# First loads, the first norm's sum and the first scores of a two-layer hybrid encoder set in another order

## The chip, the core and the metric

One core of a Trainium2 chip runs the whole program. The metric is device time of one execution in microseconds (us), the median of several runs. TensorE multiplies matrices, VectorE (DVE) and ScalarE (ACT) work on tiles of 128 partitions, GpSimd (POOL) does simple arithmetic and can issue DMAs, SyncE (SP) only issues DMAs here. Each engine takes its instructions in order and waits on semaphores.

## The reference

Sequence 512, width 1024, two layers. Of one layer:

```
h   = RMSNorm(x)                    # x * rsqrt(mean(x*x) + eps) * gain
u   = h @ W_in                      # 44 column tiles of 128 and 32 columns of dt
a   = dilated sliding-window attention over q, k, v   (8 heads, QK-norm, shared T5 bias)
s   = bidirectional Mamba-2 scan    # 7-tap conv on x/B/C first
c   = short gated conv
x   = x + concat[a, s, c] @ W_out
x   = x + W_down(SiLU(g) * v),  [g, v] = conv3(RMSNorm(x) @ W_up)
```

The T5 bias is one small table of 32 x 8, expanded once per run to a row of 1024 values for each head and shared by both layers.

## The kernel before

x is held transposed in SBUF as eight tiles of 128 x 512 (`X`). Every fp32 product of the projections is made from three single-pass matmuls: weights and activations are split into a high part (rounded to the matmul's format) and a low part (the rest), and high x high, high x low, low x high are summed (`products`, lines 993 to 997). A **chunk** of weights is 128 x 1024 fp32 (512 KB): eight blocks, one for each tile of x, that make one 128-column output tile. For each chunk SP loads it into one of two slots (`load`, line 285, line 289 in the traces), ScalarE copies it to the high part (`w_high`, line 421, traced as line 423), GpSimd subtracts for the low part (`w_low`, line 331, traced as line 333), and TensorE runs 24 matmuls (`block_of`, line 1011). A slot is loaded again once the low part of the chunk in it is made, so the load of chunk g waits for the low part of chunk g - 2; `w_high` of chunk g waits in ScalarE's order until chunk g - 2 has been used (`high_after`, line 425).

The order of chunks (line 64) is: eight of q and k, dt, four of v, twelve of xbc, then the rest. RMSNorm is applied late: the chunks multiply x times gain (`norm_high` 432, `norm_low` 667 give the high and low part), and each output is scaled by 1/rms afterwards. The sum of squares over the partitions is a matmul with ones (`norm_sum`, 1027, traced as 1029), after which ScalarE makes Ln and Exp (`root`, 441) and VectorE empties the first bank (801).

**Start of the run.** SP issues (lines 269 to 277): constants (448 KB), the first two tiles of x (512 KB), onehot (128 KB), log_count (32 KB) and table for the bias, six tiles of x in three loads, all params (450 KB), then the weights. TensorE makes the bias row (987), VectorE adds log_count (661), and GpSimd's queue stores the row 23 times for each head to a scratch in HBM (373, 736 KB) before its first `w_low`. ScalarE makes `w_high(0)`, then for the first norm eight squares (`norm_square`, 436) that alternate with VectorE's adds (`norm_add`, 673) in two buffers, then the eight high parts (`norm_high`), then `w_high(1)`. VectorE makes the adds and then the low parts. TensorE's first chunk waits for the low parts of x and of the weights, `norm_sum(0)` stands behind chunk 0, and from chunk 1 on a head's QK-norm sum (`qk_sum`, 1039, traced as 1046) stands behind each chunk.

**Lead into attention.** After v, TensorE runs the first xbc chunk whole (line 1220), waits for the normalised q and k, for v's copies (531) and for dt, and makes the scores of units 0 and 1 (`qk`, 1058, traced as 1063). A unit is a head's 128 queries. Then the loop over 32 units puts two or three xbc blocks, the scores two units ahead, and the transposes of the unit's probabilities (`turn`, 1065, traced as 1070) in turn. VectorE scales the xbc bank by 1/rms (`xbc_scale`, 687), takes scores plus bias and their maximum (`at_neg_max`, 719, traced as 726), then makes six taps of the 7-tap conv (`tap`, 693, traced as 705), the maximum of unit 1, and unit 0's normalisation (`at_normalize`, 729, traced as 732 and 733). ScalarE makes the next `w_high`, the centre tap (`centre_tap`, 466, traced as 472) out of the scaled bank, and unit 0's Exp (478). VectorE's order at this place:

```
838            xbc_scale(0)
839            at_neg_max(0)
840            for m in range(6):
841                tap(0, m)
842            for u in range(UNITS):
844                    at_neg_max(u + 1)
850                at_normalize(u)
```

Of the kernel before, what the change touches and what calls it, by code (L numbers as in the profile page):

```python
# [22 lines left out]
KT = D_MODEL // P  # L23
# [103 lines left out]
def build_trunk(nc, a):  # L127
# [90 lines left out]
    con_landed, setup_landed, par_landed = sem("con_landed"), sem("setup_landed"), sem("par_landed")  # L218
# [49 lines left out]
    def _(sp):  # L268
        sp.dma_start(CON[:, :, :], a["constants"]).then_inc(con_landed.handle, 16)
        x_rows = a["x_t"].rearrange("(k p) s -> p k s", p=P)  # L270
        sp.dma_start(X[:, 0:2, :], x_rows[:, 0:2, :]).then_inc(x_landed[0].handle, 16)
        sp.dma_start(rm["onehot"][:, :], a["onehot"]).then_inc(setup_landed.handle, 16)
        sp.dma_start(rm["log_count"][:, :], a["log_count"]).then_inc(setup_landed.handle, 16)
        sp.dma_start(rm["table"][:, :], a["rel_table"]).then_inc(setup_landed.handle, 16)
        for i in range(1, 4):
            sp.dma_start(X[:, 2 * i:2 * i + 2, :], x_rows[:, 2 * i:2 * i + 2, :]).then_inc(x_landed[i].handle, 16)
        sp.dma_start(PAR[:, :, :], a["params"].rearrange("l p n -> p l n")).then_inc(par_landed.handle, 16)
# [13 lines left out]
        for layer in range(DEPTH):  # L291
            now[0] = layer
            for pos, (kind, i) in enumerate(CHUNKS):
                if kind == "dt":
                    g = layer * NCH + pos
                    sp.wait_ge(w_lo.handle, g - 1)
                    sp.dma_start(W[:, g % 2, 0:512].rearrange("p (a n) -> p a n", a=2),
                                 a["w_dt"][2 * layer:2 * layer + 2, :, :].rearrange("a p n -> p a n"))\
                        .then_inc(w_landed[g % 2].handle, 16)
                elif kind in ("o1", "o2"):  # L300
                    load(pos, a["w_out"], layer * 2 * KT + OUT_ORDER.index((i, int(kind[1]) - 1)))
                elif kind == "up":
                    load(pos, a["w_up"], layer * 2 * FF_T + i)
                elif kind == "dn":
                    last = i % DOWN_C == DOWN_C - 1
                    load(pos, a["w_down"], layer * DOWN_C * KT + i, (FF_T - (DOWN_C - 1) * KT) * P if last else CHUNK)
                else:
                    first = {"qk": C_QK, "v": C_V, "xbc": C_XBC, "z": C_Z, "sc": C_SC}[kind]
                    load(pos, a["w_in"], layer * C_DT + first + i)
                if (kind, i) == ("v", 2):  # L310
                    for h in range(2):
                        if layer == 0:
                            sp.wait_ge(bias_stored.handle, 16)
                        sp.wait_ge(*w_used.at(1))
                        bias(h)
                for h in range(2, HEADS):
                    if kind == "xbc" and XBC_ORDER.index(i) == 2 + BLOCKS_BEFORE[4 * h - 6] // KT:
                        sp.wait_ge(*at_neg.at(4 * (h - 1)))
                        bias(h)
# [8 lines left out]
    def _(pool):  # L328
# [38 lines left out]
        def gate(t):  # L367
# [4 lines left out]
        pool.wait_ge(bias_row.handle, 2)  # L372
        g.dma_start(scratch[:, :, :], rm["bias_row"][:, :].unsqueeze(1).to_broadcast([HEADS, COPIES, REL]))\
            .then_inc(bias_stored.handle, 16)
        w_low(0)
        w_low(1)
        for layer in range(DEPTH):
            now[0] = layer
            for pos in range(POS["sc", 0]):
                low_after(*CHUNKS[pos])  # L380
            for s, (kind, i) in enumerate(SLOTS):
# [36 lines left out]
    def _(act):  # L418
# [21 lines left out]

        def root(name, src, mean_scale):
            n = NORMS.index(name)
            act.wait_ge(*ss_done.at(n + 1))
            dst = (RSTD, RSTD2, rm["rstd_ssd1"][:, :], RSTD)[n]
            sc.activation(dst, src, ACT.Ln, bias=EPSC[:, 0:1], scale=mean_scale).then_inc(ln_done.handle, 1)
            act.wait_ge(*ln_done.at(n + 1))
            sc.activation(dst, dst, ACT.Exp, scale=-0.5).then_inc(root_done.handle, 1)
# [46 lines left out]
        act.wait_ge(con_landed.handle, 16)  # L494
        w_high(0)
        for layer in range(DEPTH):
            now[0] = layer
            sc.preload_act_table_set("natural_log_exp_and_others")
            if layer == 0:
                act.wait_ge(par_landed.handle, 16)  # L500
                for k in range(KT):
                    act.wait_ge(x_landed[k // 2].handle, 16)
                    norm_square(0, k)
                for k in range(KT):
                    norm_high(0, k)
                w_high(1)
# [12 lines left out]
            act.wait_ge(*dt_x.at(1))  # L519
            sc.activation(SM[:, 1, :], SM[:, 1, :], ACT.Exp).then_inc(dt_e.handle, 1)  # L520
# [130 lines left out]
    def _(dve):  # L651
# [4 lines left out]
        dve.wait_ge(con_landed.handle, 16)  # L656
        v.tensor_tensor(SEL[:, :], con["ident"][:, 0:64], con["ident"][:, 64:128], ALU.add).then_inc(sel_done.handle, 1)
        dve.wait_ge(setup_landed.handle, 48)
        for r in range(2):
            dve.wait_ge(bias_mm.handle, r + 1)  # L660
            v.tensor_tensor(rm["bias_row"][:, 512 * r:512 * r + 512], BANK[0:HEADS, r, :],
                            rm["log_count"][:, 512 * r:512 * r + 512], ALU.add).then_inc(bias_row.handle, 1)
        for i in range(4):
            dve.wait_ge(x_landed[i].handle, 16)
        dve.wait_ge(par_landed.handle, 16)
# [7 lines left out]
        def norm_add(norm, k):  # L673
# [3 lines left out]
            v.tensor_tensor(SQ[:, 0, :], SQ[:, 0, :], SQ[:, 1, :], ALU.add).then_inc(sq_added.handle, 1)  # L677

# [111 lines left out]
        for layer in range(DEPTH):  # L790
            now[0] = layer
            if layer == 0:
                for k in range(1, KT):
                    norm_add(0, k)
                for k in range(KT):
                    norm_low(0, k)
            root_ready("norm1")
            for n in range(8):
# [3 lines left out]
                if n == 0:  # L802
                    v.tensor_tensor(RSTD2, RSTD, RSTD, ALU.mult).then_inc(square_done.handle, 1)
                    v.tensor_copy(T[64:128, 0, :], RS[64:128, 0, :]).then_inc(dt_row.handle, 1)
                if n >= 2:
# [31 lines left out]

            xbc_scale(0)
            at_neg_max(0)
# [142 lines left out]
    def _(pe):  # L982
        mm, transpose = nc.tensor.matmul, nc.tensor.transpose

        pe.wait_ge(setup_landed.handle, 48)
        for r in range(2):
            mm(BANK[0:HEADS, r, :], rm["table"][:, :], rm["onehot"][:, 512 * r:512 * r + 512], start=True, stop=True)\
                .then_inc(bias_mm.handle, 1)
        pe.wait_ge(con_landed.handle, 16)
        pe.wait_ge(sel_done.handle, 1)  # L990
        pe.wait_ge(bias_row.handle, 2)
# [144 lines left out]
        def row_sums(h):  # L1136
# [6 lines left out]
            if h % 8 == 0:  # L1143
                pe.wait_ge(*tok_copied.at(5 * (h // 8) + 1))
            for d in range(2):
# [50 lines left out]
        for layer in range(DEPTH):  # L1196
            now[0] = layer
            for n in range(8):
                for k in range(KT):
                    if n == 0:  # L1200
                        pe.wait_ge(*n_lo.at(k + 1))
                    block_of("qk", n, k)
                if n >= 1:
                    qk_sum(n - 1)
                else:
                    norm_sum(0)
# [13 lines left out]
            tile("xbc", XBC_ORDER[0])  # L1220
            pe.wait_ge(*qk_norm.at(8))
            pe.wait_ge(*v_copied.at(QT))
            pe.wait_ge(*dt_x.at(1))
            qk(0)
            qk(1)
# [165 lines left out]
```

## Time and profile before

| | us |
|---|---|
| Median of 3 runs | 1827.57 (1826.72 to 1828.56) |
| The profiled execution, its own time | 1825.72 |
| Its span, first to last instruction | 1823.9 |
| TensorE busy | 1749.2 (96%) |
| GpSimd busy | 826.9 (45%) |
| VectorE busy | 965.6 (53%) |
| ScalarE busy | 678.1 (37%) |

The span begins at 0 and all positions in the run are counted from it. The mean granted TensorE clock is 0.991 of full speed. A busy matmul's end is modelled, so matmuls overlap in the timeline; the start of the next one gives the pace.

### The profile page before, as it was taken

How to read it: one execution, taken by the hardware profiler on the slowest of the kernel's cores; microseconds unless marked ns; L12 is line 12 of the kernel's file. 1: busy time of each engine (PE TensorE's matmuls, PEld its weight loads, DVE VectorE, ACT ScalarE, POOL GpSimd, SP SyncE). 2: the span in 40 equal slices, each digit the busy share in tenths (PEclk: the TensorE clock that was granted, in tenths of full speed). 3: DMA queues.
4: the chain of work that ended last, by engine and by line, in shares of the span. 5: the costliest groups of instructions: out<-in, count | busy, mean ns of one | idle time of the engine just before them, and what ended most of it. 6: DMA issues, size and time to landing. Idle time of an engine off the chain costs nothing.

```text
span 1823.9 us, 19195 instructions
## 1 busy us (share of the span) xinstructions
PE 1749.2 (96%) x7428; PEld 1306.2 (72%) x7428; DVE 965.6 (53%) x1315; ACT 678.1 (37%) x917; POOL 826.9 (45%) x411
## 2 busy tenths in 40 slices
PE   4999999998999999999999999999998999999999
PEld 2765557776777888888877555677776788888887
DVE  3257665755786554442223666478476855444200
ACT  4434434334334333332233444433353343333221
POOL 2331224555744555554434212166556455555543
PEclk9999999999999999999999999999999999999999
DMA  5321212121222333323333212122111222233233
GB/s 144 95 80 55 77 47 65 52 69 58 62 79 91 93 94 99 96 87 96 95 93 95 67 55 77 36 69 64 64 59 59 92 93 92 93 94 100 87 96 110
DMA packets 42955, 147.27 MB, mean 81 GB/s; under 512 B 4880, under 2 KB 5648, under 8 KB 42864
## 3 DMA queue, kind: packets, MB, share of 16 engines
q1 hardware_dynamic: 42480, 145.28, 25.6%
q0 software_dynamic: 384, 0.75, 0.4%
q8 instruction: 60, 0.98, 0.2%
q14 instruction: 31, 0.25, 0.0%
HBM read 143.17 MB, written 2.85 MB: 80 GB/s over the span
## 4 chain that ended last, share of the span: by engine, by line
PE 82%; DVE 8%; issue 4%; ACT 3%; POOL 2%; DMA 1%; SPq 0%; DVEq 0%; ACTq 0%; POOLq 0%
PE banks L995 23%; PE banks L997 23%; PE banks L996 23%; PE banks L1080 3%; PE banks L1063 3%; PE banks L1070 2%; DVE sb_t_normed L785 1%; PE banks L1157 1%; ACT sb_e L577 1%; PE banks L1046 1%; DVE sb_e L754 1%; DVE sb_e L747 1%; DVE sb_sc_acc L910 1%; PE banks L1169 1%; DVE sb_t_normed L765 1%
## 5 line engine op out<-in xcount | busy, mean ns | idle before, releaser
L333 POOL TENSOR_TENSOR sb_w_lo<-sb_w_raw,sb_w_hi 128x1024 fp32r<-128x1024 f32 x258 | 628.7, 2437 | 840.7 <-ACT sb_w_hi L423 840.6
L423 ACT ACTIVATE sb_w_hi<-sb_w_raw 128x1024 fp32r<-128x1024 f32 x258 | 273.3, 1059 | 838.5 <-PE banks L997 836.6
L995 PE MATMUL banks<-sb_h_hi,sb_w_hi 128*128 128x512 f32 x1360 | 560.4, 412 | 22.7 <-DVE sb_h_lo L670 18.2
L997 PE MATMUL banks<-sb_h_hi,sb_w_lo 128*128 128x512 f32 x1360 | 539.9, 397 | 0.0
L996 PE MATMUL banks<-sb_h_lo,sb_w_hi 128*128 128x512 f32 x1360 | 539.8, 397 | 0.0
L995 PEld LDWEIGHTS banks<-sb_h_hi,sb_w_hi 128*128 128x128 f32 x1360 | 258.4, 190 | 94.2 <-issue 34.6
L996 PEld LDWEIGHTS banks<-sb_h_lo,sb_w_hi 128*128 128x128 f32 x1360 | 258.4, 190 | 62.1 <-issue 7.2
L997 PEld LDWEIGHTS banks<-sb_h_hi,sb_w_lo 128*128 128x128 f32 x1360 | 258.3, 190 | 60.5
L995 PE MATMUL banks<-sb_ff_hi,sb_w_hi 128*128 128x512 f32 x352 | 138.9, 395 | 0.0
L997 PE MATMUL banks<-sb_ff_hi,sb_w_lo 128*128 128x512 f32 x352 | 138.9, 395 | 0.0
L996 PE MATMUL banks<-sb_ff_lo,sb_w_hi 128*128 128x512 f32 x352 | 138.9, 395 | 0.0
L958 DVE TENSOR_TENSOR banks<-banks,sb_rstd 128x512 f32<-128x512 f32 x88 | 61.5, 699 | 145.0 <-PE banks L997 135.8
L973 DVE TENSOR_TENSOR sb_x_stream<-banks,sb_x_stream 128x512 f32<-128x512 f32 x16 | 11.1, 692 | 199.2 <-PE banks L997 199.2
L486 ACT ACTIVATE sb_probs_t<-banks 128x512 f32<-128x512 f32 x64 | 38.3, 598 | 141.3 <-PE banks L1070 141.3
L754 DVE TENSOR_TENSOR sb_e<-sb_e,sb_cb 128x1024 f32<-128x1024 f32 x32 | 56.7, 1772 | 45.2 <-ACT sb_e L577 45.0
L413 POOL TENSOR_TENSOR sb_ff_lo<-sb_ff_prod,sb_ff_hi 128x512 fp32r<-128x512 f32 x44 | 57.0, 1296 | 51.4 <-DVE sb_ff_hi L969 51.4
L997 PEld LDWEIGHTS banks<-sb_ff_hi,sb_w_lo 128*128 128x128 f32 x352 | 66.3, 188 | 15.6
L996 PEld LDWEIGHTS banks<-sb_ff_lo,sb_w_hi 128*128 128x128 f32 x352 | 66.3, 188 | 15.5
L995 PEld LDWEIGHTS banks<-sb_ff_hi,sb_w_hi 128*128 128x128 f32 x352 | 66.3, 188 | 15.4
L705 DVE SCALAR_TENSOR_TENSOR sb_xc<-banks,sb_params,sb_xc 128x509 f32<-128x509 f32 (+2 forms) x96 | 71.5, 747 | 2.3
L1063 PE MATMUL banks<-sb_k,sb_q 64*128 64x512 f32 x128 | 71.5, 641 | 0.0
L1070 PEld LDWEIGHTS banks<-sb_constants,sb_probs 128*128 128x128 f32 x256 | 27.4, 143 | 59.6 <-issue 41.9
(181 smaller groups left out, 2320.3 us busy)
## 6 DMA issues: line engine op xcount, KB each, us to landing
sb_w_raw<-w_in SPq DMA_DIRECT2D x88, 512.0 KB, 3.5
sb_w_raw<-w_up SPq DMA_DIRECT2D x88, 512.0 KB, 3.5
sb_w_raw<-w_out SPq DMA_DIRECT2D x32, 512.0 KB, 3.5
sb_w_raw<-w_down SPq DMA_DIRECT2D x32, 512.0 KB, 3.5
sb_bias_t<-bias_rows SPq DMA_DIRECT2D x16, 448.0 KB, 4.4
sb_w_raw<-w_down SPq DMA_DIRECT2D x16, 384.0 KB, 3.1
sb_x_stream<-x_t SPq DMA_DIRECT2D x4, 512.0 KB, 5.6
out_t<-sb_x_stream SPq DMA_DIRECT2D x8, 256.0 KB, 3.9
```

The costliest lines, as they stand in the source:

```text
L333: g.tensor_tensor(WLO[:, n % 2, :], W[:, n % 2, :], WHI[:, n % 2, :].bitcast(F32), ALU.subtract).then_inc(w_lo.handle, 1)
L413: g.tensor_tensor(FLO[:, t, :], FP[:, :], FHI[:, t, :].bitcast(F32), ALU.subtract).then_inc(ff_lo.handle, 1)
L423: sc.activation(WHI[:, n % 2, :], W[:, n % 2, :], ACT.Copy).then_inc(w_hi.handle, 1)
L705: ins = v.scalar_tensor_tensor(acc[:, lo:hi], src[:, lo + o:hi + o], par(PA_CONV7 + 8 * n + t), acc[:, lo:hi], ALU.mult, ALU.add)
L754: v.tensor_tensor(E[:, h % 2, :, :], E[:, h % 2, :, :], CB[:, :, :], ALU.mult).then_inc(g_done.handle, 1)
L958: v.tensor_tensor(bank(b), bank(b), RSTD, ALU.mult).then_inc(up_scaled.handle, 1)
L995: mm(out, whi, hhi, start=start, stop=False)
L996: mm(out, whi, hlo, start=False, stop=False)
L997: return mm(out, wlo, hhi, start=False, stop=stop)
L1063: mm(bank(2 + u % 2), Q[hs, h // 2, P * qt:P * qt + P], K[hs, h // 2, :], start=True, stop=True).then_inc(at_qk.handle, 1)
L1070: ins = transpose(BANK[:, 4 + u % 2, P * j:P * j + P], PR[:, u % 2, P * j:P * j + P], con["ident"])
L1080: ins = mm(BANK[half:half + 64, 6, :], V[:, j, 64 * h:64 * h + 64], PTS[:, h % 2, j, :], start=j == 0, stop=j == QT - 1)
```

## The change

At the start, SP first loads the first 18 columns of params (both norms' and the QK gains), then the first two x tiles, chunk 0, the other x tiles, constants, chunk 1, the three inputs of the bias, and the rest of params. ScalarE makes two high parts of x, `w_high(0)`, the other six, four squares, `w_high(1)`, and four more; each square now has a buffer of its own, in space that QK-norm uses later. VectorE makes the low parts first and then the adds. The bias row moves: its matmuls stand behind chunk 1, in two other banks, VectorE's adds behind the first output tile, and the store on GpSimd's queue behind `w_low(4)`. `norm_sum(0)` stands behind the second block of chunk 1, in both layers. In both layers, units 0 and 1 make their scores behind the fifth block of the first xbc chunk, and VectorE's first maximum stands ahead of the scaling of that chunk's bank.

```diff
@@ block.sync
-        sp.dma_start(CON[:, :, :], a["constants"]).then_inc(con_landed.handle, 16)
         x_rows = a["x_t"].rearrange("(k p) s -> p k s", p=P)
-        sp.dma_start(X[:, 0:2, :], x_rows[:, 0:2, :]).then_inc(x_landed[0].handle, 16)
-        sp.dma_start(rm["onehot"][:, :], a["onehot"]).then_inc(setup_landed.handle, 16)
...
-        sp.dma_start(PAR[:, :, :], a["params"].rearrange("l p n -> p l n")).then_inc(par_landed.handle, 16)
+        sp.dma_start(PAR[:, :, 0:PA_CONV7], par_rows[:, :, 0:PA_CONV7]).then_inc(gains_landed.handle, 16)
+        load_x(0)
...
+                if layer == 0 and (kind, i) == ("qk", 0):
+                    for piece in range(1, 4):
+                        load_x(piece)
+                    sp.dma_start(CON[:, :, :], a["constants"]).then_inc(con_landed.handle, 16)
+                if layer == 0 and (kind, i) == ("qk", 1):
+                    sp.dma_start(rm["onehot"][:, :], a["onehot"]).then_inc(setup_landed.handle, 16)
...
+                    sp.dma_start(PAR[:, :, PA_CONV7:PA_N], par_rows[:, :, PA_CONV7:PA_N]).then_inc(par_landed.handle, 16)
@@ block.gpsimd
-        pool.wait_ge(bias_row.handle, 2)
-        g.dma_start(scratch[:, :, :], rm["bias_row"][:, :].unsqueeze(1).to_broadcast([HEADS, COPIES, REL]))\
-            .then_inc(bias_stored.handle, 16)
...
                 low_after(*CHUNKS[pos])
+                if layer == 0 and CHUNKS[pos] == ("qk", 2):
+                    pool.wait_ge(bias_row.handle, 2)
+                    g.dma_start(scratch[:, :, :], rm["bias_row"][:, :].unsqueeze(1).to_broadcast([HEADS, COPIES, REL]))\
+                        .then_inc(bias_stored.handle, 16)
@@ block.scalar
+        def first_square(k):
+
+            sc.activation(QKSQ[:, k, :], X[:, k, :], ACT.Square).then_inc(sq_done.handle, 1)
...
-        act.wait_ge(con_landed.handle, 16)
-        w_high(0)
...
             if layer == 0:
-                act.wait_ge(par_landed.handle, 16)
+                act.wait_ge(gains_landed.handle, 16)
                 for k in range(KT):
                     act.wait_ge(x_landed[k // 2].handle, 16)
-                    norm_square(0, k)
+                    norm_high(0, k)
+                    if k == 1:
+                        w_high(0)
                 for k in range(KT):
-                    norm_high(0, k)
-                w_high(1)
+                    first_square(k)
+                    if k == 3:
+                        w_high(1)
@@ block.vector
+        def first_add(k):
+            dve.wait_ge(*sq_done.at(k + 1))
+            if k >= 2:
+                dve.wait_ge(*sq_added.at(k - 1))
+            v.tensor_tensor(SQ[:, 0, :], SQ[:, 0, :] if k >= 2 else QKSQ[:, 0, :], QKSQ[:, k, :], ALU.add).then_inc(sq_added.handle, 1)
...
             if layer == 0:
+                dve.wait_ge(gains_landed.handle, 16)
+                for k in range(KT):
+                    dve.wait_ge(x_landed[k // 2].handle, 16)
+                    norm_low(0, k)
                 for k in range(1, KT):
-                    norm_add(0, k)
-                for k in range(KT):
-                    norm_low(0, k)
+                    first_add(k)
...
+                if n == 0 and layer == 0:
+                    setup()
...
+            at_neg_max(0)
             xbc_scale(0)
-            at_neg_max(0)
             for m in range(6):
                 tap(0, m)
@@ block.tensor
+                    if (n, k) == (1, 1):
+                        if layer == 0:
+                            pe.wait_ge(con_landed.handle, 16)
+                        norm_sum(0)
+                if n == 1 and layer == 0:
+                    bias_rows()
                 if n >= 1:
                     qk_sum(n - 1)
-                else:
-                    norm_sum(0)
...
-            tile("xbc", XBC_ORDER[0])
-            pe.wait_ge(*qk_norm.at(8))
-            pe.wait_ge(*v_copied.at(QT))
-            pe.wait_ge(*dt_x.at(1))
-            qk(0)
-            qk(1)
+            for k in range(KT):
+                block_of("xbc", XBC_ORDER[0], k)
+                if k == 4:
+                    pe.wait_ge(*qk_norm.at(8))
+                    pe.wait_ge(*v_copied.at(QT))
+                    pe.wait_ge(*dt_x.at(1))
+                    pe.wait_ge(bias_row.handle, 2)
+                    qk(0)
+                    qk(1)
```

`setup` holds VectorE's lines 656 to 662 (the wait for the constants, the selectors, the two adds of the bias row) without the wait of line 658, and then the wait for the rest of params; `bias_rows` holds TensorE's lines 985 to 988. Both use banks 4 and 5 in place of 0 and 1. TensorE waits for the bias row just ahead of the first scores, in place of line 991.

## Rows read from the trace of the kernel before

**Rows 1.** Page, part 1: busy us, share of the span, instructions.
```profile
PE 1749.2 (96%) x7428; PEld 1306.2 (72%) x7428; DVE 965.6 (53%) x1315; ACT 678.1 (37%) x917; POOL 826.9 (45%) x411
```

**Rows 2.** Chain that ended last, 0-330 us: start, us, what.
```profile
4.41 0.47 SPq L277
...
27.07 0.69 DVE sb_squares L677
...
28.69 0.77 PE banks L995
...
35.81 0.86 PE banks L1029 x2
42.24 0.86 PE banks L1046 x2
```

**Rows 3.** Timeline, 111-125 us, the lead into attention, layer 0.
```profile
111.96 2.40 ACT L531 ACTIVATE sb_v<-banks,sb_rstd_columns 128x512 f32<-128x512 f32 x4
...
116.49 1.98 PE L1063 MATMUL banks<-sb_k,sb_q 64*128 64x512 f32 x4
...
117.56 0.76 ACT L472 ACTIVATE sb_bc<-banks,sb_params 128x512 f32<-128x512 f32 x1
...
118.35 4.67 DVE L705 SCALAR_TENSOR_TENSOR sb_bc<-banks,sb_params,sb_bc 128x509 f32<-128x509 f32 x6
...
124.28 1.11 PE L1070 MATMUL banks<-sb_constants,sb_probs 128*128 128x128 f32 x4 [3.18 <-DVE sb_probs L733]
```

**Rows 4.** Timeline, 1004-1036 us, TensorE, the same place in layer 1.
```profile
1019.60 1.12 PE L1070 MATMUL banks<-sb_constants,sb_probs 128*128 128x128 f32 x4 [3.18 <-DVE sb_probs L733]
```

**Rows 5.** Tile x_stream, 0-40 us: its loads' starts, and landing.
```profile
L276 SPq DMA_DIRECT2D sb_x_stream<-x_t x3: 420/469/470, 2.9 to 3.9; - x3
L271 SPq DMA_DIRECT2D sb_x_stream<-x_t x1: 418/418/418, 1.2 to 1.2; - x1
...
DMA to landing us min/median/max: 4.8/5.6/7.0
```

**Rows 6.** Waits, 0-60 us: who for whom, total, times, longest.
```profile
ACT L423 <- DMA sb_w_raw<-w_in: 13.4, 1, 13.4
```

**Rows 7.** DMA issues, 0-40 us: KB each, us to landing.
```profile
bias_rows<-sb_bias_row POOLq DMA_DIRECT2D x1, 736.0 KB, 16.9
sb_params<-params SPq DMA_DIRECT2D x1, 450.0 KB, 7.7
```

**Rows 8.** Timeline, 0-70 us: start, us, engine, what [idle before <-releaser].
```profile
6.91 3.58 PE L987 MATMUL banks<-sb_onehot,sb_table 32*8 32x512 f32 x4 [6.91 <-DMA sb_table<-rel_table]
...
11.51 0.83 POOL L373 DMA_DIRECT2D bias_rows<-sb_bias_row  x1 [11.05 <-DVE sb_bias_row L661]
...
14.74 1.06 ACT L423 ACTIVATE sb_w_hi<-sb_w_raw 128x1024 fp32r<-128x1024 f32 x1
...
15.88 2.34 POOL L333 TENSOR_TENSOR sb_w_lo<-sb_w_raw,sb_w_hi 128x1024 fp32r<-128x1024 f32 x1 [3.55 <-ACT sb_w_hi L423]
...
26.95 5.00 ACT L434 ACTIVATE sb_h_hi<-sb_x_stream,sb_params 128x512 fp32r<-128x512 f32 x8
```

**Rows 9.** Timeline, 918-936 us, VectorE and GpSimd.
```profile
925.61 2.40 POOL L333 TENSOR_TENSOR sb_w_lo<-sb_w_raw,sb_w_hi 128x1024 fp32r<-128x1024 f32 x1 [1.79 <-ACT sb_w_hi L423]
...
926.18 2.38 DVE L670 SCALAR_TENSOR_TENSOR sb_h_lo<-sb_x_stream,sb_params,sb_h_hi 128x512 fp32r<-128x512 f32 x1 [1.01 <-ACT sb_h_hi L434]
...
934.40 2.55 POOL L333 TENSOR_TENSOR sb_w_lo<-sb_w_raw,sb_w_hi 128x1024 fp32r<-128x1024 f32 x1 [6.39 <-ACT sb_w_hi L423]
```

**Rows 10.** Line 289, the weight load issued in 10-30 us.
```profile
L289 SPq DMA_DIRECT2D sb_w_raw<-w_in x1: 328/328/328, 18.3 to 18.3; - x1
...
DMA to landing us min/median/max: 11.5/11.5/11.5
```

**Rows 11.** Stretch 510-512 us: busy of five engines, PEclk, DMA, GB/s.
```profile
510.00:512.00 2.00, 1.97 (x5) 1.09 (x4) 2.00 (x3) 0.00 (x0) 0.54 (x1) 0.50 0.00 0
```

**Rows 12.** Timeline, 505-515 us, TensorE.
```profile
509.47 0.79 PE L995 MATMUL banks<-sb_mh_ssd,sb_w_hi 128*128 128x512 f32 x1 [1.74 <-DVE sb_ml_ssd L681]
```

More of the change, by code:

```diff
@@ L216, in build_trunk @@
     scratch = nc.dram_tensor("bias_rows", [HEADS, COPIES, REL], F32).ap()
-    con_landed, setup_landed, par_landed = sem("con_landed"), sem("setup_landed"), sem("par_landed")
+    con_landed, setup_landed = sem("con_landed"), sem("setup_landed")
+    gains_landed, par_landed = sem("gains_landed"), sem("par_landed")
     x_landed = [sem(f"x_landed{i}") for i in range(4)]
@@ L268, in _, with load_x @@
     def _(sp):
-        sp.dma_start(CON[:, :, :], a["constants"]).then_inc(con_landed.handle, 16)
         x_rows = a["x_t"].rearrange("(k p) s -> p k s", p=P)
-        sp.dma_start(X[:, 0:2, :], x_rows[:, 0:2, :]).then_inc(x_landed[0].handle, 16)
-        sp.dma_start(rm["onehot"][:, :], a["onehot"]).then_inc(setup_landed.handle, 16)
-        sp.dma_start(rm["log_count"][:, :], a["log_count"]).then_inc(setup_landed.handle, 16)
-        sp.dma_start(rm["table"][:, :], a["rel_table"]).then_inc(setup_landed.handle, 16)
-        for i in range(1, 4):
+        par_rows = a["params"].rearrange("l p n -> p l n")
+        def load_x(i):
             sp.dma_start(X[:, 2 * i:2 * i + 2, :], x_rows[:, 2 * i:2 * i + 2, :]).then_inc(x_landed[i].handle, 16)
-        sp.dma_start(PAR[:, :, :], a["params"].rearrange("l p n -> p l n")).then_inc(par_landed.handle, 16)
+        sp.dma_start(PAR[:, :, 0:PA_CONV7], par_rows[:, :, 0:PA_CONV7]).then_inc(gains_landed.handle, 16)
+        load_x(0)
         def bias(h):
@@ L309, in _ @@
                     load(pos, a["w_in"], layer * C_DT + first + i)
+                if layer == 0 and (kind, i) == ("qk", 0):
[4 more added lines that the diff above has]
+                    sp.dma_start(rm["onehot"][:, :], a["onehot"]).then_inc(setup_landed.handle, 16)
+                    sp.dma_start(rm["log_count"][:, :], a["log_count"]).then_inc(setup_landed.handle, 16)
+                    sp.dma_start(rm["table"][:, :], a["rel_table"]).then_inc(setup_landed.handle, 16)
+                    sp.dma_start(PAR[:, :, PA_CONV7:PA_N], par_rows[:, :, PA_CONV7:PA_N]).then_inc(par_landed.handle, 16)
                 if (kind, i) == ("v", 2):
@@ L519, in _ @@
             act.wait_ge(*dt_x.at(1))
+            act.wait_ge(par_landed.handle, 16)
             sc.activation(SM[:, 1, :], SM[:, 1, :], ACT.Exp).then_inc(dt_e.handle, 1)
@@ L655, in _, with setup @@
         v.memset(EPSC[:, 1:2], EPS * HEAD_DIM).then_inc(eps_done.handle, 1)
[L656 to L665, printed above, removed]
+        def setup():
+            dve.wait_ge(con_landed.handle, 16)
+            v.tensor_tensor(SEL[:, :], con["ident"][:, 0:64], con["ident"][:, 64:128], ALU.add).then_inc(sel_done.handle, 1)
+            for r in range(2):
+                dve.wait_ge(bias_mm.handle, r + 1)
+                v.tensor_tensor(rm["bias_row"][:, 512 * r:512 * r + 512], BANK[0:HEADS, 4 + r, :],
+                                rm["log_count"][:, 512 * r:512 * r + 512], ALU.add).then_inc(bias_row.handle, 1)
+            dve.wait_ge(par_landed.handle, 16)
         def norm_low(norm, k):
@@ L983, in _, with bias_rows @@
         mm, transpose = nc.tensor.matmul, nc.tensor.transpose
[L985 to L991, printed above, removed]
+        def bias_rows():
+            pe.wait_ge(setup_landed.handle, 48)
+            for r in range(2):
+                mm(BANK[0:HEADS, 4 + r, :], rm["table"][:, :], rm["onehot"][:, 512 * r:512 * r + 512], start=True, stop=True)\
+                    .then_inc(bias_mm.handle, 1)
         def products(out, whi, wlo, hhi, hlo, start, stop):
@@ L1144, in row_sums @@
                 pe.wait_ge(*tok_copied.at(5 * (h // 8) + 1))
+            if h == 0:
+                pe.wait_ge(sel_done.handle, 1)
             for d in range(2):
```

## The prediction

> **What bounds the kernel now.** I read the page first: TensorE is busy for 96% of the span [rows 1], so whatever lengthens its queue or makes it wait is paid in full, and other engines count only where TensorE waits for them. Then the chain that ended last: until 28.69 us it holds no matmul of a projection, only DMA issues, a weight load, and squares and adds in turn, the last add at 27.07 [rows 2]; from there it runs along TensorE. The first fp32 sum of q and k ends at 42.24 + 0.86 = 43.10 [rows 2], where chunk 2 begins. I use this point as the ruler: all behind it is TensorE's queue as before, except the lead into attention, read in the timeline. There TensorE waits 3.18 us for unit 0's probabilities, in layer 0 [rows 3] and in layer 1 [rows 4].
>
> **The change, part by part. Loads.** Before, 960 KB (constants and two x tiles) had landed at 1.2 + 4.8 = 6.0 us, and 2657 KB (with the bias's inputs and all of x) at 3.9 + 7.0 = 10.9 [rows 5]; chunk 0 ended at the 3619th KB, and ScalarE had waited for it to 13.4 [rows 6]. After, chunk 0 is complete at 18 + 512 + 512 = 1042 KB: I take 6.5. All of x is complete at 2578 KB: 10.7; chunk 1 at 3538 KB: 13.2. The 18 KB of gains are 256 runs of 72 B at the head of the queue, and no row has such runs. From below they cost only their bytes; from above, as many runs of 1800 B (the whole params load) landed at 4.41 + 7.7 = 12.1 [rows 2, 7], 1.2 us behind the last of x. I take 0.3, nearer the lower end for a twenty-fifth of the bytes; it is within the 6.5.
>
> On short runs the Trainium skill's page "DMA: Bandwidth & Descriptors" (Bandwidth) says that transfers under 64 KB are dominated by their descriptors, and gives 0.68 us for 4 KB in 64 packets. By an estimate from that page 256 packets take 2.7 us, and the gain below would be 2.4 us smaller; no row here shows it.
>
> **First chunk.** A ScalarE copy takes 1.06 and a GpSimd subtraction 2.34 [rows 8]; with 0.1 for each hop TensorE starts at 6.5 + 0.1 + 1.06 + 0.1 + 2.34 + 0.1 = 10.2. Chunk 0 lasts 35.81 - 28.69 = 7.12 [rows 2], to 17.3; x's tiles land ahead of their blocks.
>
> **Chunk 1 waits.** ScalarE makes a tile's high part in 5.00 / 8 = 0.62 [rows 8]. The last two follow x's landing: 10.7 + 1.3 = 12.0. Four squares of the same shape end at 14.5 and `w_high(1)` at 15.6, its load long done. GpSimd starts at 15.7, waits about 0.2 for an add that VectorE is in, and ends at 18.2. TensorE begins chunk 1 at 18.3: a wait of 1.0 where there was none.
>
> **The sum of squares.** The four squares behind `w_high(1)` end at 15.6 + 2.5 = 18.1, but VectorE's adds stop behind GpSimd. A VectorE operation with two SBUF inputs doesn't proceed while a `w_low` runs: one issued at 926.18 lasts 2.38, over three times an add's 0.69, to 0.55 after GpSimd's end at 928.01 [rows 2, 9]. So the fourth of the seven adds ends at 18.2 + 0.55 = 18.75, and three more at 0.69 end at 20.85. TensorE has finished two blocks at 18.3 + 2 x 0.70 = 19.7 and waits 1.2 for `norm_sum`. From 20.9: 0.86 for the sum and six blocks, 4.2, to 26.0.
>
> **The bias row.** Its two matmuls took 3.58 in idle time at the start [rows 8]; now they stand in TensorE's queue. At the pace of the fp32 sums (0.86 each [rows 2]) that is 1.7, to 27.7; the first `qk_sum` ends at 28.55. VectorE is held in `setup` until the second of them, so the second tile is scaled about 29; its square is due at 34. `w_low(2)` ends about 26.7, under these sums. Gain at the ruler: 43.1 - 28.55 = **14.55**.
>
> **The store.** GpSimd's DMA of 736 KB, issued at 11.51, took 16.9, to 28.4 [rows 7, 8]; a weight load issued inside it at 18.3 took 11.5, to 29.8, past the store's end [rows 10]. It lay under the idle start. Now it is issued when `w_low(4)` is done, 3.65 after the end of chunk 2, and lasts until 20.55 after it. Chunk 6's load is issued ahead of it; chunk 7's is held to 21.95, and its parts are ready at 25.6. Chunks follow each other at 42.24 - 36.67 + 0.86 = 6.43 [rows 2], so chunk 7 begins at 26.6. I cost the store at nothing, with a cover of 1.0; if it is 3 us longer, that is 2 lost.
>
> **Layer 1's `norm_sum`.** The root comes 1.4 later. `w_low(2)`, at 934.40 for 2.55 [rows 9], then ends at 938.35; chunk 2 is due at 938.4. Price 0 to 0.3; I take 0.1.
>
> **Scores inside the leading chunk.** The step looks like a gain, and I make it a loss. TensorE has the same work ahead of the first transposes in either order. What they wait for is VectorE's six taps, 4.67 long, which stand ahead of unit 0's normalisation; they begin at 118.35, when ScalarE's centre tap is done (117.56 + 0.76) [rows 3], and that needs the bank of the whole chunk. The scores of two units, busy 1.98 from 116.49 [rows 3] and 2.1 with their hops, now stand ahead of the chunk's end, so bank, centre tap, taps and probabilities come 2.1 later while TensorE's other work doesn't: the wait grows from 3.18 to 5.3. The earlier maximum of unit 0 saves nothing, since it lay beside the centre tap. v's copies end at 111.96 + 2.40 = 114.36 [rows 3] and the fifth block about 114.3: 0.1 more. Two layers: **4.4 lost**. Bounds: 0 if the delay is hidden after all; above, 4.4 and some more half clock behind the longer wait.
>
> **Clock.** In the stretch from 510 us the granted clock is 0.50 [rows 11], the lower of its two levels (1.2 of 2.4 GHz), behind two waits close together, the second 1.74 [rows 12]. My two waits in chunk 1 are of that kind, 1.0 and 1.2. Those 2 us at half clock cost 1.0; I take 0.3, as the waits are shorter than that row's.
>
> **Sum.** -14.55 + 4.4 + 0.1 + 0.3 = -9.75. Against the profiled execution's 1825.72 that is 1816.0; the runs' median of 1827.57 stands 1.85 above it, so I say **1817.8**.
>
> **The rivals.**
> (a) *Scores hidden.* If the first transposes wait for the first scores and not for the chunk's end, the 4.4 go: 1813.4. For it: the maximum of unit 0 is ready 2 us earlier. Against: the taps stand between, and in both layers the wait ends at VectorE's normalisation. 12%.
> (b) *A slow head of the queue.* If the short runs cost as much as params' long ones, 1.2 instead of 0.3, every later landing is 0.9 later: 1818.7. 5%. By the page named above it would be 1820.2.
> (c) *Covers too thin.* Chunk 7 waits 2 for the store, or chunk 1 runs at half clock to its end, or the wait of 5.3 brings more half clock than 3.18 did: 1 to 4 less gain, 1819 to 1822. 15%.
> (d) *Adds not held.* If the adds run beside GpSimd, `norm_sum` waits for nothing: 1816.6. The held operation [rows 9] speaks against. 8%.
> (e) *The loads arrive no earlier.* With all of x and chunk 0 at 13.4 as before, chunk 1 begins 2.7 later, at 21.0: 1820.5. Against: bytes landed in the order of issue [rows 5]. 3%.
> (f) *Slower than before.* The store is the mechanism: if beside a busy weight stream it lasts longer than the 16.9 it took beside an almost idle one, it holds the loads issued inside it. Past its cover of 1.0 each us is a us of TensorE, so the gain of 9.75 is gone at 16.9 + 1.0 + 9.75 = 27.7, and at 32 the time is 1832. For it: the load inside it ended only after it [rows 10]. Against: it had other loads beside it for its first 3 us. 2%.
> The forecast itself: 55%.
>
> **Numbers.** A measurement of this kernel can tell some 0.2%, 3.7 us, from no change, so faster means below 1823.9. All of these but (f) and the far end of (c), with two of its parts together, lie there: 0.94 faster, 0.04 within, 0.02 slower. The range reaches down to (a) with (d) and up to the far end of (c): 1812.2 to 1821.8.
>
> **What would show it.** Right: the first projection matmul near 10 us; waits near 1 us ahead of chunk 1 and of its third block; the bias matmuls near 26; a wait near 5.3 us ahead of the first transposes in both layers; the store's landing about 20 us behind chunk 2's end, and no wait at chunk 7. Wrong: a wait there of 3 us or less, a first matmul past 13 us, or a wait at chunks 6 to 8 that a weight load ends.

## The result, and the profile after

The changed kernel takes 1816.87 us (median of five runs, 1815.71 to 1819.99), beside 1826.72 (1825.88 to 1828.56) for the kernel before in the same session: 0.9949 of its time (95% interval in brackets, here and below: [0.9934, 0.9963]), 9.85 us less. The forecast was 1817.8 and *faster*.

The profiled execution is one of the longer ones: 1819.32 us with a span of 1817.3, so its difference to the profiled execution of before (1825.72, span 1823.9) is only 6.4. Where those 6.4 come from is read below, and why it isn't 9.85.

Part 1 of the page, against [rows 1]:

```profile
PE 1751.4 (96%) x7428; PEld 1308.2 (72%) x7428; DVE 968.8 (53%) x1315; ACT 676.6 (37%) x916; POOL 826.3 (45%) x411
```

TensorE has the same 7428 matmuls and is still the bound. The span fell by 6.6 us: TensorE's busy time rose by 2.2, so its idle time fell by 8.8.

**The start.** The timeline of 0 to 32 us (start, length, engine, line, operation, count, and in brackets the idle time ahead and what ended it). Lines 1012, 1017, 1051, 1068, 697 and 342 are 987, 995, 1029, 1046, 677 and 333 of before:

```profile
10.62 0.77 PE L1017 MATMUL banks<-sb_h_hi,sb_w_hi 128*128 128x512 f32 x1 [10.62 <-POOL sb_w_lo L342]
...
15.05 6.68 DVE L697 TENSOR_TENSOR sb_squares<-sb_squares,sb_qk_sq 128x512 f32<-128x512 f32 x6
...
15.52 2.48 POOL L342 TENSOR_TENSOR sb_w_lo<-sb_w_raw,sb_w_hi 128x1024 fp32r<-128x1024 f32 x1 [5.04 <-ACT sb_w_hi L433]
...
21.88 1.10 PE L1051 MATMUL banks<-sb_squares,sb_constants 128*128 128x512 f32 x2 [1.27 <-DVE sb_squares L697]
...
27.09 1.88 PE L1012 MATMUL banks<-sb_onehot,sb_table 32*8 32x512 f32 x4
...
28.90 1.12 PE L1068 MATMUL banks<-sb_qk_sq,sb_constants 128*128 128x512 f32 x2
```

The first projection matmul starts at 10.62 where it started at 28.69 [rows 2]. In its place TensorE waits 1.27 for the adds ahead of `norm_sum`, and the bias row's four records stand in its queue. The chain that ended last shows the adds one by one (start, length, engine, tile, line), where [rows 2] showed them ahead of everything:

```profile
14.34 0.61 DVE sb_squares L697
15.05 0.70 DVE sb_squares L697
15.85 2.72 DVE sb_squares L697
18.66 0.70 DVE sb_squares L697
19.45 0.70 DVE sb_squares L697
20.25 0.70 DVE sb_squares L697
21.04 0.70 DVE sb_squares L697
21.88 1.10 PE banks L1051 x2
...
27.16 1.81 PE banks L1012 x4
28.96 1.06 PE banks L1068 x2
```

One add, the third, lasts 2.72 instead of 0.70. GpSimd's subtraction of chunk 1 ended at 15.52 + 2.48 = 18.00, the held add 0.57 later: the picture of [rows 9]. The first sum of q and k ends at 28.96 + 1.06 = 30.02, against 43.10: 13.1 us gained at the ruler.

**The lead into attention.** The timeline of 101 to 116 us (1085, 725 and 1092 are 1063, 705 and 1070 of [rows 3]):

```profile
101.39 1.95 PE L1085 MATMUL banks<-sb_k,sb_q 64*128 64x512 f32 x4
...
102.52 0.69 DVE L746 CUSTOM_DVE_ANT_0 sb_scores<-banks,sb_bias_t 128x512 f32<-128x512 f32 x1 [4.62 <-PE banks L1085]
...
106.63 0.76 ACT L486 ACTIVATE sb_bc<-banks,sb_params 128x512 f32<-128x512 f32 x1
...
107.29 0.71 ACT L492 ACTIVATE sb_probs<-sb_scores,sb_neg_max 128x512 f32<-128x512 f32 x1
107.42 4.67 DVE L725 SCALAR_TENSOR_TENSOR sb_bc<-banks,sb_params,sb_bc 128x509 f32<-128x509 f32 x6 [1.06 <-ACT sb_bc L486]
...
112.81 0.49 DVE L753 TENSOR_SCALAR sb_probs<-sb_probs,sb_softmax_recips 128x512 f32<-128x512 f32 x1
...
113.35 1.12 PE L1092 MATMUL banks<-sb_constants,sb_probs 128*128 128x128 f32 x4 [5.27 <-DVE sb_probs L753]
```

and layer 1, in TensorE's timeline of 990 to 1020 us, against [rows 4]:

```profile
1013.85 1.12 PE L1092 MATMUL banks<-sb_constants,sb_probs 128*128 128x128 f32 x4 [5.27 <-DVE sb_probs L753]
```

The scores come early, and unit 0's maximum with them, at 102.52. Nothing follows from that: ScalarE's Exp of unit 0 (line 492) begins at 107.29 and is done by 108.1, but the normalisation (line 753, at 112.81) stands behind the six taps, the taps behind the centre tap, and this behind the last block of the chunk, which the scores now push back. TensorE waits 5.27 us where it waited 3.18, in both layers.

**The store.** The DMA issues of 0 to 70 us (size, us from issue to landing), and the one weight load that is issued inside the store, at 45.7, with who waited for it:

```profile
bias_rows<-sb_bias_row POOLq DMA_DIRECT2D x1, 736.0 KB, 17.0
...
sb_params<-params SPq DMA_DIRECT2D x1, 18.0 KB, 2.0
```

```profile
L289 SPq DMA_DIRECT2D sb_w_raw<-w_in x1: 328/328/328, 45.7 to 45.7; - x1
...
  ACT sb_w_hi L433: 6.2, 1
...
DMA to landing us min/median/max: 11.8/11.8/11.8
```

The store is issued at 39.21 and lands at 56.2; the load inside it lands at 45.7 + 11.8 = 57.5, after it, as in [rows 10]. Only a part of its bytes moved beside the store: SyncE's queue moved 0.26 MB from 45.7 to 49 us and nothing from 49 to 52, by the DMA queues of these stretches. ScalarE waits 6.2 us for this load, TensorE not at all: GpSimd has chunk 7's low part done at 61.1, and chunk 7 begins at 61.64.

**Where the profiled 6.4 comes from.** The starts of the same matmuls in both timelines, after against before: chunk 2 is 13.1 earlier, the first transposes of layer 0 (113.35 against 124.28) 10.9, the second ones (119.70 against 129.31) 9.6, those of layer 1 (1013.85 against 1019.60) 5.8, the end 6.6. So the longer wait takes 2.1 in either layer, as its 5.27 - 3.18 says. Another 1.3 go right behind it in layer 0, where TensorE runs at half clock longer. Some 1.7 go between the two leads, in work that the change doesn't touch: both profiles have a wait of 1.9 us for the same operation of GpSimd there (1.89 at 479.33, before 1.88 at 489.24), and behind it the granted clock of this profile is at half from about 480.9 to 484.3, while that of before stays at 1.00. And 1.0 comes back behind the second lead. The windows (length, busy time of each engine, then the granted clock, the DMA share and GB/s); in before the work of the last one stands at 490 to 496 us, with 1.00 throughout:

```profile
core 0: us, PE busy (x) PEld busy (x) DVE busy (x) ACT busy (x) POOL busy (x), PEclk, DMA share, GB/s
...
114.00:116.00 2.00, 2.00 (x8) 1.62 (x7) 0.49 (x1) 1.30 (x3) 0.00 (x0) 0.50 0.00 0
...
118.00:120.00 2.00, 2.00 (x6) 0.80 (x6) 0.19 (x1) 0.00 (x0) 0.00 (x0) 0.72 0.00 0
...
482.00:484.00 2.00, 2.00 (x6) 1.52 (x6) 1.23 (x2) 0.00 (x0) 1.50 (x2) 0.50 0.12 16
```

A granted clock of 0.50 is the lower of the two levels, 1.2 of 2.4 GHz. It holds from the transposes at 113.35 to about 119, though in before it was over 2.8 us after the start of the transposes at 124.28. In layer 1 it is the other way round: before, the half clock lasted some 5 us from the transposes on, and after, about 3. So these stretches differ between profiles of the same work. That the scatter between runs of one kernel (1815.71 to 1819.99 here) comes from them is likely, but only one execution of each set of runs has a profile, so it isn't shown.

### The profile page after: what moved, and what is told of

The parts are those of the page before. It is cut to its first block, busy times and chain, and to the rows that moved or that the text cites. A ratio compares the mean times of both kernels' runs of the same rounds, so it can differ in the third digit from the quotient of the medians.

```text
span 1817.3 us, 19199 instructions
## 1 busy us (share of the span) xinstructions
PE 1751.4 (96%) x7428; PEld 1308.2 (72%) x7428; DVE 968.8 (53%) x1315; ACT 676.6 (37%) x916; POOL 826.3 (45%) x411
## 4 chain that ended last, share of the span: by engine, by line
PE 82%; DVE 8%; issue 5%; ACT 3%; POOL 2%; DMA 1%; SPq 0%; DVEq 0%; POOLq 0%; ACTq 0%
PE banks L1017 23%; PE banks L1019 23%; PE banks L1018 23%; PE banks L1102 3%; PE banks L1085 3%; PE banks L1092 2%; DVE sb_t_normed L805 1%; PE banks L1181 1%; ACT sb_e L593 1%; PE banks L1068 1%; DVE sb_e L774 1%; DVE sb_e L767 1%; DVE sb_sc_acc L934 1%; PE banks L1193 1%; DVE sb_t_normed L785 1%
## 5 line engine op out<-in xcount | busy, mean ns | idle before, releaser
L997 DVE TENSOR_TENSOR sb_x_stream<-banks,sb_x_stream 128x512 f32<-128x512 f32 x16 | 11.1, 692 | 199.2 <-PE banks L1019 199.2
```

## The experiments

Each run is compared with runs of the kernel before on the same chip: median 1825.52 for the first four, 1826.35 for the next four, 1826.46 for the last.

**1. The changed kernel again**, as the base for the rest.

> The changed kernel as it is, beside the others on one chip. 1816.9 us as before within 2 us, some 9.9 under the kernel before. It is the ruler for the other runs.

Measured: 1817.79 us (1816.73 to 1819.14), 0.9954 [0.9942, 0.9967]. TensorE's waits ahead of all transposes are 12.0 in all and 5.3 at the longest, as in the first profile (11.9 and 5.3); in before they were 7.8 and 3.2. The wait for the adds is 2.2, where it was 1.27. TensorE's waits (us in all, times, longest), of before and of the changed kernel's first profile:

```profile
PE banks L1070 <- DVE sb_probs L733: 7.8, 6, 3.2
```

```profile
PE banks L1092 <- DVE sb_probs L753: 11.9, 6, 5.3
```

**2. The start alone** (the lead into attention as in the kernel before).

```diff
-            for k in range(KT):
-                block_of("xbc", XBC_ORDER[0], k)
-                if k == 4:
-                    pe.wait_ge(*qk_norm.at(8))
...
-                    qk(0)
-                    qk(1)
+            tile("xbc", XBC_ORDER[0])
+            pe.wait_ge(*qk_norm.at(8))
...
+            qk(0)
+            qk(1)
```

(and on VectorE `xbc_scale(0)` ahead of `at_neg_max(0)` again.)

> The changed kernel with the lead into attention as before: whole chunk, then the scores of units 0 and 1, VectorE's scaling ahead of its first maximum. My theory (the scores delay the six taps by 2.1 us in each layer): both waits ahead of the first transposes go back from 5.27 to 3.2 us, and the time falls by about 4.4, to 1812.5 (1810.5 to 1814). Rival (scores inside the chunk are hidden, or help): no change, 1816.9 within 1, or slower by up to 4.

Measured: 1814.20 us (1811.91 to 1814.75), 0.9931 [0.9919, 0.9944]: 11.3 less than before, and 3.6 less than the whole change on the same chip, a little less of a gain than the 4.4 expected. TensorE's waits:

```profile
PE banks L1092 <- DVE sb_probs L753: 7.7, 6, 3.2
```

The wait is back at 3.2. The scores' step takes time away from the change. In this profile chunk 1 runs at half clock behind a wait of 1.9 for the adds, which the profiles of the whole change don't show:

```profile
23.00:24.00 1.00, 1.00 (x3) 0.66 (x2) 0.00 (x0) 0.57 (x1) 0.00 (x0) 0.50 0.00 0
```

The first sum of q and k therefore ends at 31.49 instead of 30.02. Experiment 4's profile shows the same behind a wait of 1.8 (31.23). The code of the start is the same in all of them.

**3. The scores alone** (the kernel before with that step and nothing else; the same lines with the signs turned).

> The kernel before with the lead into attention alone changed, in both layers. My theory: both waits grow from 3.18 to 5.3 us, time up by about 4.4 on the kernel before: 1831 (1829.5 to 1834, by the stretch at half clock behind the waits). Rival (the step helps, and the start gave less than 14): down by up to 4, 1823 to 1827. With the run above the two parts should add up to the whole: -14.3 and +4.4.

Measured: 1831.32 us (1829.42 to 1832.98), 1.0029 [1.0017, 1.0040]: 5.8 more than before. Its waits:

```profile
PE banks L1070 <- DVE sb_probs L733: 12.0, 6, 5.3
```

By itself the step makes the kernel slower, with the wait that was forecast. Two waits of 2.1 more are 4.2. In its profile another 1.4 stand in the very first chunk, which this edit doesn't touch: its first sum of q and k starts at 43.47 instead of 42.08, with some 13 matmuls at half pace against some 6. So the rest of the 5.8 may be no more than the scatter of the start; one profile doesn't settle it. The two halves add up within the noise: -11.3 + 5.8 = -5.5, the whole on that chip -7.7, and each of these has an interval of some 2 us to either side.

**4. The taps out of the way.** If it is the taps that hold unit 0, then the early scores could pay once the taps stand behind it. VectorE takes the maxima of units 0 and 1 and the normalisation of unit 0 first, then three taps behind each of the first two units; ScalarE takes unit 0's exponential ahead of the centre tap.

```diff
+            at_soft(0)
             high_after("xbc", XBC_ORDER[0])
             centre_tap(0)
...
             at_neg_max(0)
+            at_neg_max(1)
+            at_normalize(0)
             xbc_scale(0)
-            for m in range(6):
-                tap(0, m)
...
+                if u < 2:
+                    for m in range(3):
+                        tap(0, 3 * u + m)
```

> The changed kernel, scores inside the chunk kept, with unit 0's softmax taken ahead of the conv of the leading chunk: ScalarE makes unit 0's Exp ahead of the next high part and the centre tap; VectorE makes the maxima of units 0 and 1 and unit 0's normalisation ahead of the scaling, and the six taps three by three behind the normalisations of units 0 and 1. My theory (the wait ahead of the first transposes is the six taps and nothing else): both waits of 5.27 us go, with the half clock behind them (some 2.9 and 1.5 us of loss), and the time falls by 12 to 16, to 1801 to 1805. Rival (the first transposes wait for the scores or for the chunk's end in another way): the waits stay above 3 us and the time within 4 of 1816.9.

Measured: 1803.83 us (1801.51 to 1804.45), 0.9875 [0.9862, 0.9889], 14.0 less than the changed kernel on the same chip. The waits:

```profile
PE banks L1098 <- DVE sb_probs L755: 1.4, 4, 0.4
```

5.27 us of waiting per layer are gone, and the granted clock is 1.00 throughout the lead of layer 0, as it is in layer 1, so the half clock behind the wait is gone too. Twice 5.27 is 10.5; the other 3.5 are of the size of that half clock (5.7 and 3.0 us of it in the first profile, which cost half their length, some 4.3).

**5. The same with the scores behind the whole chunk**, which asks whether it was the scores' place or the taps'.

```diff
-            for k in range(KT):
-                block_of("xbc", XBC_ORDER[0], k)
-                if k == 4:
...
+            tile("xbc", XBC_ORDER[0])
...
+            qk(0)
+            qk(1)
```

> As soft_first (unit 0's softmax ahead of the conv), but the scores of units 0 and 1 stand behind the whole leading chunk, as in the kernel before. It asks whether the scores' place matters at all once the taps are out of the way. My theory: no wait at the first transposes either way (scores, maximum, Exp and normalisation take some 3.6 us behind the chunk, TensorE has 4.5 of other work there), so 1803.8 within 1.5. Rival (the scores inside the chunk are what hides the softmax): a wait of 2 us or more comes back in each layer, 1808 or above.

Measured: 1803.88 us (1802.84 to 1805.82), 0.9879 [0.9865, 0.9892], and the same line of waits:

```profile
PE banks L1098 <- DVE sb_probs L755: 1.4, 4, 0.4
```

The place of the scores makes no difference that can be measured (some 2 us) once unit 0's softmax stands ahead of the conv. The gain of experiment 4 is that of this order. The edit moves ScalarE's Exp and unit 1's maximum along with the taps, and no run moves the taps alone; that the taps are most of it is read from the changed kernel's lead, where Exp was done by 108.1 and the taps held VectorE until 112.01.

**6. The bias row as filler.** Experiment 4 with the bias's matmuls ahead of `norm_sum`, in the time in which TensorE waits for the adds.

```diff
                         if layer == 0:
+                            bias_rows()
                             pe.wait_ge(con_landed.handle, 16)
                         norm_sum(0)
-                if n == 1 and layer == 0:
-                    bias_rows()
```

> As soft_first, with the two matmuls of the bias row moved from behind chunk 1 to the place ahead of norm_sum, behind the chunk's second block, where TensorE waits for the adds. My theory (that wait, 1.3 to 2.2 us, is idle time that the 1.8 us of bias matmuls can take): the wait goes, the first sum of q and k ends 1.3 to 1.8 us earlier, 1802 to 1802.6. Rival (what follows, the weights of chunk 2 or VectorE held in setup, is late next): 1803.8 within 0.7.

Measured: 1802.67 us (1802.11 to 1804.38), 0.9870 [0.9855, 0.9885], the lowest of all. TensorE's timeline of 15 to 34 us:

```profile
20.16 1.88 PE L1018 MATMUL banks<-sb_onehot,sb_table 32*8 32x512 f32 x4
21.97 1.12 PE L1057 MATMUL banks<-sb_squares,sb_constants 128*128 128x512 f32 x2
...
27.12 1.02 PE L1074 MATMUL banks<-sb_qk_sq,sb_constants 128*128 128x512 f32 x2
```

The bias's 1.88 us now stand where the wait was, `norm_sum` follows at its old time without a wait, and the first sum of q and k ends at 28.14 instead of 30.02 (31.23 in experiment 4's own profile, with its half clock). In the time, 1.2 less than experiments 4 and 5, this lies inside the scatter: shown in the trace, not settled by the clock.

**7. `norm_sum` behind chunk 1's fifth block** in layer 0, the changed kernel otherwise; the other way to cover the adds.

```diff
-                    if (n, k) == (1, 1):
+                    if (n, k) == (1, 1 if layer else 4):
```

> The changed kernel with norm_sum of layer 0 behind the fifth block of chunk 1 instead of the second; layer 1 as it is. My theory: the wait for the adds (1.3 to 2.2 us) is hidden behind three blocks, and the root comes 0.5 later at most: 1.0 to 1.8 less, 1815.1 to 1816.3. Rival (the low part of chunk 2 is next): TensorE waits ahead of chunk 2 instead, 1816.5 to 1818.

Measured: 1817.17 us (1814.58 to 1817.90), 0.9946 [0.9934, 0.9959]. The wait for the adds is gone and the sum of q and k starts at 26.70 instead of 28.90, but the median is that of the changed kernel and misses the forecast. The wait ahead of chunk 2 that the rival asked for is not there either: the sum ends at 27.83 and chunk 2 begins at 27.85. Inconclusive: 2 us at the start are no more than the scatter.

**8. GpSimd behind the adds.** `w_low(1)` waits for all seven adds, to see whether it is what holds them.

```diff
         w_low(0)
+        pool.wait_ge(sq_added.handle, 7)
         w_low(1)
```

> The changed kernel with GpSimd's low part of chunk 1 held back until all seven adds of the squares are done. It asks what holds the adds. My theory (GpSimd's subtraction): the adds follow each other at some 0.7 to 0.8 us and the last ends at about 18.5 instead of 21.7; norm_sum waits for nothing, but chunk 1 waits for its low part until about 21, so the time is 1817 within 1.5. Rival (the squares or the adds themselves are slow): the last add ends at 20 us or later, and the time is 2 us or more above 1817.

Measured: 1823.0 us (1821.13 to 1824.80), 0.9982 [0.9971, 0.9993]. VectorE's and GpSimd's timelines of 7 to 36 us, and TensorE's waits:

```profile
14.82 4.72 DVE L698 TENSOR_TENSOR sb_squares<-sb_squares,sb_qk_sq 128x512 f32<-128x512 f32 x6
```

```profile
19.61 2.34 POOL L342 TENSOR_TENSOR sb_w_lo<-sb_w_raw,sb_w_hi 128x1024 fp32r<-128x1024 f32 x1 [9.37 <-DVE sb_squares L698]
```

```profile
PE banks L1018 <- POOL sb_w_lo L342: 14.8, 2, 10.4
```

The six adds take 4.72 without the subtraction beside them and 6.68 with it: 1.96 of holding. The adds end at 19.54 instead of 21.74 (18.5 expected). The Trainium skill's page "SBUF — State Buffer" (Who interferes with whom) says that VectorE and GpSimd share one pair of ports under an exclusive lock; the held add, and its absence here, agree. The order as a whole loses 5, where I had expected the time to stay: chunk 1 now waits 14.8 - 10.4 = 4.4 for its low part, and TensorE runs at half pace for some 5 us behind it. I had that price too low. The held add is the cheaper of the two.

**9. The store twice** (a second one of the same size to a place that nothing reads, and SyncE waiting for both).

```diff
                         .then_inc(bias_stored.handle, 16)
+                    g.dma_start(spare[:, :, :], rm["bias_row"][:, :].unsqueeze(1).to_broadcast([HEADS, COPIES, REL]))\
+                        .then_inc(spare_stored.handle, 16)
```

> The changed kernel with the bias store issued twice in a row on GpSimd's queue, the second time to a spare place; SP waits for both ahead of the bias loads. It asks whether a store inside the weight stream holds the loads issued during it, and how thin the cover is: in the changed kernel chunk 7's load took 11.8 us, landed 1.3 us behind the store, and its parts were ready 0.5 us ahead of need. My theory (every us of store past that cover is a us of TensorE): the second store ends near 70 us, chunk 7's load near 71.5, TensorE waits 11 to 14 us ahead of chunk 7, and with a stretch at half clock behind it the time is 1829 to 1833. Rival (the loads share the DMA engines with the store and get through): chunk 7 waits less than 4 us, 1817 to 1821.

Measured: 1832.33 us (1829.37 to 1833.97), 1.0031 [1.0020, 1.0042]. The DMA issues of 30 to 90 us, the waits of all engines in 40 to 90 us, and TensorE's:

```profile
bias_rows<-sb_bias_row POOLq DMA_DIRECT2D x1, 736.0 KB, 29.8
...
spare_rows<-sb_bias_row POOLq DMA_DIRECT2D x1, 736.0 KB, 29.5
```

```profile
ACT sb_w_hi L438 <- DMA sb_w_raw<-w_in: 19.5, 1, 19.5
```

```profile
PE banks L1073 <- ACT sb_qk_sq L532: 11.1, 1, 11.1
```

Both stores land after 29.5 to 29.8 us, and the change is slower than before. The forecast's rule (past 16.9 and its cover each us is one of TensorE) gives 29.8 - 16.9 - 1.0 = 11.9; TensorE waits 11.1. The time lies more than that above the changed kernel: the two kernels' differences to before, each on its own chip, are 5.9 and -7.7 (-9.85 in the first session), so 13.6 to 15.7. Part of the rest is half clock: behind the wait the granted clock is 0.50 until about 75.5 us. The wait stands elsewhere than I had put it, though. ScalarE, which works in order, sits in `w_high` for the held load, a square of q and k stands behind it, and TensorE waits for that square ahead of its sum, before it comes to the chunk whose weights are late.

## Why the prediction was right, point by point

**Direction, time and range: right.** The forecast gain was 9.75 and the medians differ by 9.85. That they agree to 0.1 is luck: on another chip the same two kernels differ by 7.7, and the terms below are off by more than that. In the first profile the terms come to -13.1 + 2 x 2.1 + 0.3 = -8.6, and stretches at half clock, most of them in places that the forecast didn't name, take a net 2.0 of it back, which gives the spans' 6.6. The range (1812.2 to 1821.8) holds every single run of the changed kernel.

**Loads and first chunk: right.** First matmul at 10.62 for 10.2. Rival (b), a slow head of the queue, didn't happen: the 18 KB of short runs landed 2.0 us after their issue, everything else in time. The 2.7 us by estimate from the page "DMA: Bandwidth & Descriptors" of the Trainium skill are not seen here. Rival (e) falls with them.

**Wait ahead of chunk 1: didn't come in this profile.** Chunk 0 lasted from 10.62 to about 19.0, over 8 us instead of 7.12, since 14 of its matmuls started 0.43 us apart, where the later ones start 0.23 apart. That is longer than `w_low(1)` took, to 18.0, so the 1.0 forecast as a wait went as slow matmuls. Where fewer matmuls were slow the wait came in part: 0.2 in experiment 1's profile (7 slow ones), 0.7 in experiment 9's (8). `norm_sum` starts at 21.8 to 22.0 in all three, so either way it lies under the adds and costs nothing.

**Sum of squares: right in mechanism, 0.9 short.** The add was held as forecast (rival (d) is refuted here and by experiment 8). But it was the third of the seven, not the fourth: the forecast left out that VectorE makes its low parts until 14.3 and only then starts to add. So four adds follow instead of three, at 0.79 from start to start instead of 0.69: the last ends at 21.74, not 20.85. `norm_sum` begins at 21.88 for 20.9, after a wait of 1.27 for 1.2. The fp32 sums took 1.10 and 1.06 for 0.86, the bias row 1.81 for 1.7. Together the ruler stands at 30.02 for 28.55, and the gain there was 13.1 for **14.55**: this is the term that was mis-sized, by 1.5. Experiment 2 measures the start by itself at 11.3, with 11.6 at the ruler of its profile.

**Store: right.** It landed 20.6 us behind the end of chunk 2 (20.55 forecast), held the load of chunk 7 past its own end, and cost TensorE nothing; chunk 7 had 0.5 us to spare, where I had 1.0. Experiment 9 puts the wait of rival (f) at 11.1, where its rule gives 11.9; the half clock behind the wait comes on top and was not in the rule.

**Layer 1's `norm_sum`: right in size.** The sum behind chunk 1 starts 8.16 earlier than before there (929.24 for 937.40), the one behind chunk 2 7.89 (935.94 for 943.83): 0.27 lost, where I took 0.1 out of 0 to 0.3.

**Scores inside the chunk: right, and the main point.** 5.27 for 5.3 in both layers. Experiments 2 and 3 put the step at 3.6 and 5.8 us lost, 4.4 forecast. Rival (a), which would have made it free, is refuted: early scores don't help a unit whose probabilities stand behind the taps. Experiments 4 and 5 show that the order of the conv and unit 0's softmax decides, and the scores' place doesn't.

**Clock: wrong place, and a part of (c).** The 0.3 stood for half clock behind the waits in chunk 1. The first profile shows none there; those of experiments 2 and 4 do, and it costs 1.5 and 1.2 at the ruler. The stretch behind the longer wait ran at half clock for 5.7 us in layer 0 of the profile, 2.8 in before. Since it went the other way in layer 1, no fixed price can be given.

**The best version** is that of experiment 6, 1802.67 us: 0.9870 of the kernel before, and some 15 us below the changed one on the same chip.

## What to carry to other kernels

When a step is moved ahead so that its result is there sooner, read what the consumer stands behind on its own in-order engine; here the result waited for six taps, and the move only made these later. Where two kinds of work on one engine both belong to the start of a stage, put first the one for which the bottleneck waits, and spread the other behind it. A change of two parts that each have a price is worth taking apart on the chip even when the sum comes out as forecast: one part here gave 11 us and the other took 4 to 6.

## What the runs showed that I had not expected

Matmuls at half pace beside a granted clock of 1.00. In the windows of the start:

```profile
11.00:13.00 2.00, 2.00 (x6) 1.52 (x6) 2.00 (x5) 1.99 (x5) 0.00 (x0) 1.00 1.06 370
17.00:18.00 1.00, 1.00 (x6) 0.83 (x5) 1.00 (x1) 0.53 (x2) 1.00 (x1) 1.00 0.00 0
```

The columns are those above. The first row starts six matmuls in 2 us, the second six in 1 us, both with 1.00 in the clock's column: at the very start that column doesn't tell the pace, the distance of the matmuls does. Some 6 matmuls started at that pace in the profile of before, some 13 in that of experiment 3, whose start is the same code, and 14 and 7 in the changed kernel's two. The Trainium skill's page "TensorE: Matmul & The Clock Gate" (Part 1) says that the number of slow matmuls at the start differs from run to run of one kernel; the runs here agree.

Two stores side by side took 29.8 us each where one takes 17.0, so 1472 KB went in less than twice the time. A weight load on another queue, issued inside a store, landed after the store's end in both kernels. Beside one store 0.26 MB of the load moved before it stopped. Beside two it moved nothing: the load was issued at 45.8 us and landed after 25.0, and the only queue that moved anything from 45.8 to 67 us is that of the stores (packets, MB, share of the 16 DMA engines' time):

```profile
q0 software_dynamic: 284, 1.16, 96.1%
```

The granted clock fell behind a wait of 1.9 us in one profile and not in another, in the same work (the windows of the result), and behind waits of 1.8 and 1.9 in chunk 1 but not behind those of 1.3 and 2.2. A wait's length alone doesn't tell whether half clock follows.
